# Turning the normalised rows by DMA quarters and VectorE instead of TensorE, in the projection stage of a two-layer decoder step

## The diff under test

Tile 0 is turned as before. Tiles 1 to 8 are read back from `y_all` once their store has landed, in four DMA transfers of 128 KB. Quarter j holds the columns 256j to 256j+255 and goes to partitions 32j to 32j+31 of the tile's own buffer `o`, in pieces of 1 KB. VectorE then turns the 32x32 blocks of the whole tile with one instruction into `xT`, in the layout that TensorE and ScalarE produced before. VectorE turns tile t+1 within its turn t, ahead of the mean and variance of tile t+2. The SyncE queue issues the read-back of tile t+1 at the head of its turn t. The eight transposes and two copies of each of the tiles 1 to 8 are gone, and so are the waits that kept the two PSUM banks free for them.

```diff
--- before.py
+++ after.py
@@ -132,6 +132,21 @@
 
 
 
+QUARTERS = 4
+
+
+def load_quartered(eng, dst, src, sem):
+
+    width = src.shape[1] // QUARTERS
+    for j in range(QUARTERS):
+        eng.dma_start(dst[j * UNIT:(j + 1) * UNIT, :, :], src[:, j * width:(j + 1) * width].rearrange("(i t) f -> t i f", t=UNIT)).then_inc(sem, 16)
+
+
+def quarters_turned(dve, dst, src):
+
+    return dve.transpose(dst.rearrange("p c (i t) -> p i c t", t=UNIT), src.rearrange("p i (a c) -> p i c a", a=UNIT))
+
+
 def layer_norm_steps(dve, st, x, stats, mv, rstd_in, hold):
 
     st.did(dve.bn_stats(stats[:, 0, :], x[:, 0:512]))
@@ -323,7 +338,8 @@
         gains, mp_loaded, ml_loaded, zeroed, started = (ph.sem(n) for n in ("gains", "mp_loaded", "ml_loaded", "zeroed", "started"))
         ln_steps, added, var_ready, sqrt_done, scale_ready, normed, gained, o_ready = (
             ph.sem(n) for n in ("ln_steps", "added", "var_ready", "sqrt_done", "scale_ready", "normed", "gained", "o_ready"))
-        turned, xT_ready, z_done, z_ready = (ph.sem(n) for n in ("turned", "xT_ready", "z_done", "z_ready"))
+        turned, xT_first, xT_ready, z_done, z_ready = (ph.sem(n) for n in ("turned", "xT_first", "xT_ready", "z_done", "z_ready"))
+        quartered = ph.sem2("quartered")
         squares, ms_ready, sd_ready, n_steps, lat_ready, lat_done, cT_out, kr_out = (
             ph.sem(n) for n in ("squares", "ms_ready", "sd_ready", "n_steps", "lat_ready", "lat_done", "cT_out", "kr_out"))
         q_done, q_out, k_done, k_out, v_done, v_out, r_steps, rope_out, qt_done, qT_out = (
@@ -344,6 +360,9 @@
 
         assert nc.sbuf_base <= FIXED_TOP - 2048, nc.sbuf_base
 
+        def in_quarters(t):
+            return o[:, t % 2, :].rearrange("p (i n) -> p i n", i=QUARTERS)
+
         def is_chunk(u):
             return 0 <= u < TP
 
@@ -372,7 +391,7 @@
                     sp.wait_ge(q_stored, 16 * TP)
                     sp.wait_ge(normed, NT)
                     first.load_qk(sp, d, 0)
-                    sp.wait_ge(turned, 2 * NT)
+                    sp.wait_ge(xT_ready, LAST)
                     for s in range(2):
                         sp.wait_ge(y_kept[s], 16 * len(range(s, NT, 2)))
                     first.load_qk(sp, d, 1)
@@ -383,6 +402,10 @@
                 def keep(t):
                     sp.wait_ge(o_ready, t + 1)
                     sp.dma_start(d["y_all"][rows(t)], o[:, t % 2, :]).then_inc(y_kept[t % 2], 16)
+
+                def back_in_quarters(t):
+                    sp.wait_ge(y_kept[t % 2], 16 * (t // 2 + 1))
+                    load_quartered(sp, in_quarters(t), d["y_all"][rows(t)], quartered[t % 2])
 
                 load(0)
                 if not entry:
@@ -414,6 +437,8 @@
                     u = t - 1
                     if t + 3 < NT:
                         load(t + 3)
+                    if t + 1 < NT:
+                        back_in_quarters(t + 1)
                     if is_chunk(u):
                         latents_stored(u, P)
                     if t < TP:
@@ -492,16 +517,10 @@
 
             @block.tensor
             def _(pe):
-                def rows_turned(t):
-                    u = t - 2
-                    pe.wait_ge(o_ready, t + 1)
-                    if u >= 0:
-                        pe.wait_ge(q_out, 2 * u + 2)
-                        pe.wait_ge(k_out, 2 * u + 2)
-                    elif t:
-                        pe.wait_ge(xT_ready, 2 * t)
+                def first_rows_turned():
+                    pe.wait_ge(o_ready, 1)
                     for c in range(KC):
-                        last = pe.transpose(f[4 + c // 4][:, (c % 4) * P:(c % 4 + 1) * P], o[:, t % 2, c::KC], ident[:, :])
+                        last = pe.transpose(f[4 + c // 4][:, (c % 4) * P:(c % 4 + 1) * P], o[:, 0, c::KC], ident[:, :])
                         if c % 4 == 3:
                             last.then_inc(turned, 1)
 
@@ -511,8 +530,10 @@
                     if half == 0:
                         if t == 0:
                             pe.wait_ge(w_loaded[n], 16)
-                        if n == 0:
-                            pe.wait_ge(xT_ready, 2 * t + 2)
+                        if n == 0 and t == 0:
+                            pe.wait_ge(xT_first, 2)
+                        elif n == 0:
+                            pe.wait_ge(xT_ready, t)
                         if c >= ZB:
                             pe.wait_ge(z_ready, c - ZB + 1)
                     for k in range(4 * half, 4 * half + 4):
@@ -523,7 +544,7 @@
 
                 def samples_projected(n):
                     c = NZ * LAST + n
-                    pe.wait_ge(xT_ready, 2 * LAST + 2)
+                    pe.wait_ge(xT_ready, LAST)
                     pe.wait_ge(z_ready, c - ZB + 1)
                     for k in range(KC):
                         for j in range(SGROUPS):
@@ -619,10 +640,7 @@
 
                 def inside(u):
                     pe.wait_ge(s_out, u + 1)
-                    if u + 2 < NT:
-                        pe.wait_ge(xT_ready, 2 * (u + 2) + 1)
-                    else:
-                        pe.wait_ge(q_out, 2 * u + 2)
+                    pe.wait_ge(q_out, 2 * u + 2)
                     for h in range(NH):
                         last = pe.matmul(f[4][:, h * VX:(h + 1) * VX], sm[:, h, :], vx[:, h, :], start=True, stop=True)
                     last.then_inc(intra_done, 1)
@@ -630,10 +648,7 @@
                 def carried(u):
                     if u:
                         pe.wait_ge(st_out, u)
-                    if u + 2 < NT:
-                        pe.wait_ge(xT_ready, 2 * (u + 2) + 2)
-                    else:
-                        pe.wait_ge(k_out, 2 * u + 2)
+                    pe.wait_ge(k_out, 2 * u + 2)
                     for i in range(2):
                         last = pe.matmul(f[5][:, i * 2 * VX:(i + 1) * 2 * VX], qTm[:, i, :], state[:, i, :], start=True, stop=True)
                     last.then_inc(inter_done, 1)
@@ -647,7 +662,7 @@
                 if not entry:
                     pe.wait_ge(added, 1)
                     kept_busy(pe, f[0][:, :], ident, 4)
-                rows_turned(0)
+                first_rows_turned()
                 for t in range(NT + 1):
                     u = t - 1
                     part(t, 0)
@@ -662,7 +677,7 @@
                         latents_turned(u)
                     part(t, 2)
                     if t == LAST:
-                        pe.wait_ge(xT_ready, 2 * NT)
+                        pe.wait_ge(intra_out, TP - 1)
                         kept_busy(pe, f[4][:, :], ident, 2)
                     if is_chunk(u):
                         gates_turned(u)
@@ -684,8 +699,6 @@
                     if is_chunk(u):
                         scores(u)
                     part(t, 6)
-                    if t + 1 < NT:
-                        rows_turned(t + 1)
                     part(t, 7)
                     if u == LAST:
                         state_turned()
@@ -739,6 +752,12 @@
                     TT(o[:, s, :], o[:, s, :], g[:, :], ALU.mult).then_inc(gained, 1)
                     dve.wait_ge(gained, t + 1)
                     TT(o[:, s, :], o[:, s, :], b[:, :], ALU.add).then_inc(o_ready, 1)
+
+                def rows_turned(t):
+                    dve.wait_ge(quartered[t % 2], 16 * QUARTERS * len(range(2 - t % 2, t + 1, 2)))
+                    if t >= 2:
+                        dve.wait_ge(z_done, NZ * (t - 1))
+                    quarters_turned(dve, xT[:, t % 2], in_quarters(t)).then_inc(xT_ready, 1)
 
                 def mean_squares(u):
                     dve.wait_ge(squares, 2 * u + 2)
@@ -918,6 +937,8 @@
                         latents_out(u)
                         gate_rows(u)
                         keys_out(u)
+                    if t + 1 < NT:
+                        rows_turned(t + 1)
                     if t + 2 < NT:
                         sum_and_variance(t + 2)
                     if is_chunk(u):
@@ -957,13 +978,16 @@
                     act.wait_ge(scale_ready, t + 1)
                     if t >= 2:
                         act.wait_ge(y_kept[s], 16 * (t // 2))
-                        act.wait_ge(turned, 2 * (t - 2) + 2)
+                        if t > 2:
+                            act.wait_ge(xT_ready, t - 2)
+                        else:
+                            act.wait_ge(turned, 2)
                     act.activation(o[:, s, :], base[:, s, :], ACT.Identity, bias=shift[:, s:s + 1], scale=rs[:, s:s + 1]).then_inc(normed, 1)
 
-                def rows_turned_out(t):
+                def first_rows_out():
                     for n in range(2):
-                        act.wait_ge(turned, 2 * t + n + 1)
-                        act.activation(xT[:, t % 2, 4 * n:4 * n + 4, :], f[4 + n][:, :].rearrange("p (c n) -> p c n", c=4), ACT.Copy).then_inc(xT_ready, 1)
+                        act.wait_ge(turned, n + 1)
```

(5 more changed lines are left out.)

## The program it belongs to

```python
hp = layer_norm(x_prompt, ln0_g, ln0_b)          # entry; later layers read layer_norm(..., ln2_g, ln2_b) of the layer before
...
z = jnp.einsum('bld,dn->bln', x, w_in)           # x: normalised rows, w_in: 1024 x 2216
sizes = [CONV_WIDTH] * 3 + [Q_RANK, KV_RANK, QK_ROPE] + [MLSTM_WIDTH] * 4 + [MLSTM_HEADS] * 2
...
out = layer_norm(DN_ALPHA * h1 + moe + ple, ln2_g, ln2_b)
```

## Baseline

| what | value |
|---|---|
| median of 3 executions | 2411.34 us (2411.22 to 2417.43) |
| span of the profiled execution | 2410.7 us |
| TensorE matmul busy | 2259.3 us (94%) |
| VectorE busy | 1159.3 us (48%) |
| ScalarE busy | 730.1 us (30%) |
| transposes of `o` on TensorE | 144 in the two layers, median 273 ns each |
| TensorE busy, 60 to 240 us | 30.00 of 30.00 us in each slice |

### Profiler output for the unedited kernel

One profiled execution on the slowest core, in us unless ns is written; L12 is line 12 of the kernel. 1 busy time (PEld: TensorE's weight loads), 2 busy tenths in 40 slices (PEclk: granted clock), 3 DMA queues, 4 the chain that ended last, 5 costly groups with the idle time before them and its releaser, 6 DMA issues. The chain is left out here.

```text
span 2410.7 us, 39658 instructions
## 1 busy us (share of the span) xinstructions
PE 2259.3 (94%) x14524; PEld 1160.4 (48%) x14524; DVE 1159.3 (48%) x2954; ACT 730.1 (30%) x1454; POOL 337.2 (14%) x514
## 2 busy tenths in 40 slices
PE   7999998989999999999699999898989999999986
PEld 3555555657455433333255555455655544333323
DVE  3454545665786322222345554566658752222226
ACT  2555554543211111000145555544423111100012
POOL 1021006830000300000100000297000030000011
PEclk9999999999999999999899999999999999999998
DMA  9567127643510969999753321566324156999976
GB/s 341 171 247 260 60 58 195 186 98 119 194 57 5 368 246 372 406 420 420 273 178 94 123 77 53 149 199 147 130 74 150 32 206 273 360 374 409 420 302 248
DMA packets 229642, 511.87 MB, mean 212 GB/s; under 512 B 60614, under 2 KB 138382, under 8 KB 204088
## 3 DMA queue, kind: packets, MB, share of 16 engines
q1 hardware_dynamic: 181192, 385.63, 44.4%
q0 software_dynamic: 27136, 85.62, 10.1%
q10 hardware_dynamic: 21120, 38.07, 4.2%
HBM read 382.90 MB, written 126.32 MB: 211 GB/s over the span
## 5 line engine op out<-in xcount | busy, mean ns | idle before, releaser
L519 PE MATMUL pj_zp<-pj_w,pj_xT 128*128 128x512 f32 (+1 forms) x1280 | 503.0, 539 | 9.1 <-DMA pj_w<-in_w_in 9.1
L519 PEld LDWEIGHTS pj_zp<-pj_w,pj_xT 128*128 128x128 f32 x1280 | 224.6, 191 | 206.8 <-issue 190.7
L2353 PE MATMUL op_bank<-ex_wgu,h 128*32 128x512 f32 x2688 | 297.1, 594 | 4.6 <-DMA ex_wgu<-in_e_up 4.6
L2176 PE MATMUL op_bank<-op_wout,op_hT 128*128 128x512 f32 x512 | 226.8, 601 | 1.5 <-DVE op_hT L2645 1.5
L2900 DVE TENSOR_TENSOR ex_h<-ex_sil,op_bank 128x256 f32<-128x256 f32 x42 | 17.7, 421 | 368.7 <-ACT ex_sil L2544 368.7
L2353 PEld LDWEIGHTS op_bank<-ex_wgu,h 128*32 128x32 f32 x2688 | 84.7, 110 | 191.9 <-issue 188.8
L2373 PE MATMUL op_bank<-ex_wd,ex_hT 128*32 128x512 f32 x1344 | 156.3, 606 | 8.7 <-DMA ex_wd<-in_e_down 7.2
L2176 PEld LDWEIGHTS op_bank<-op_wout,op_hT 128*128 128x128 f32 x512 | 97.3, 193 | 118.9 <-issue 116.4
L2544 ACT ACTIVATE ex_sil<-op_bank 128x256 f32<-128x256 f32 x42 | 16.1, 384 | 426.6 <-PE op_bank L2353 426.6
L1276 ACT ACTIVATE at_p<-at_s,at_nmx 128x640 f32<-128x640 f32 (+7 forms) x128 | 94.9, 741 | 159.0 <-DVE at_nmx L1239 158.6
L2248 PE MATMUL op_bank<-op_wpg,op_hT 128*128 128x512 f32 x256 | 112.7, 593 | 0.0
(11 more groups left out here) (496 smaller groups left out, 3471.2 us busy)
## 6 DMA issues: line engine op xcount, KB each, us to landing
ex_wgu<-in_e_gate SPq DMA_DIRECT2D x64, 1024.0 KB, 11.5
ex_wgu<-in_e_up SPq DMA_DIRECT2D x64, 1024.0 KB, 14.8
ex_wd<-in_e_down SPq DMA_DIRECT2D x64, 1024.0 KB, 18.4
h<-scratch_XR SPq DMA_DIRECT2D x42, 512.0 KB, 17.0
scratch_XR<-pj_zero POOLq DMA_DIRECT2D x38, 512.0 KB, 7.7
pj_w<-in_w_in SPq DMA_DIRECT2D x8, 2048.0 KB, 18.0
pc_ckv<-in_cache_ckv SPq DMA_DIRECT2D x200, 64.0 KB, 2.1
cv_cch<-scratch_Z POOLq DMA_DIRECT2D x48, 256.0 KB, 4.2
```

The costliest lines, as they stand in the source:

```text
L519: last = pe.matmul(zp[c % ZB][:, 0:cn], xT[:, t % 2, k, :], w[:, k, c0:c0 + cn], start=(k == 0), stop=(k == KC - 1), skip_group_check=True)
L2176: last = pe.matmul(op[n][:, :], hT[:, t, c, :], wout[:, c, n * 512:(n + 1) * 512], start=(c == 0), stop=(c == KC - 1))
L2353: last = pe.matmul(gu[q % 2][part], xT[q % 2][:, c, part], wgu[s][:, :, c, :], start=(c == 0), stop=(c == KC - 1), skip_group_check=True)
```

## Measured

Run time stayed within half a per cent, up by 0.42%.

| | before | after |
|---|---|---|
| median | 2411.28 us (2408.77 to 2417.43) | 2421.14 us (2420.18 to 2424.16) |
| span of the profiled execution | 2410.7 us | 2420.3 us |
| TensorE matmul busy | 2259.3 us (94%) | 2251.4 us (93%) |
| VectorE busy | 1159.3 us | 1189.8 us |
| ScalarE busy | 730.1 us | 713.0 us |

The ratio of the times is 1.0042, with a 95% interval of 1.0025 to 1.0058. The changed kernel is slower by some 10 us.

What follows compares the result with a forecast made beforehand. TensorE was taken to bound the stage. Saved transposes, late heads, lower clock and delayed later read-backs summed as -12.2 + 17.4 + 4 + 1 = +10, about 2421 us, range 2406 to 2434.

Steps and rivals of the forecast that it cites:

- Steady turns: Tiles 2 to 8 of both layers: removing eight transposes, 0.87 us together, from TensorE saves 14 x 0.87 = 12.2 us.
- The chain at the head: Head of each stage: tile 1's late read-back delays VectorE, ScalarE, then TensorE's chunk 4, to near 55.4 and 1229 us.
- Its size: Head of each stage: tile 1's late data lose 7.6 us in layer 0 and 9.8 in layer 1, 17.4 together.
- The clock: Head of each stage: a gap of about 8 us may leave TensorE at the lower clock, estimated 2 us a layer.
- Later read-backs under the zero stores: Layer 0: GpSimd's zero stores may delay some read-backs after tile 1's, 1 us more.
- The strongest rival: Stage heads: read-back lands with chunk 4's weights, only 12 to 14 us saved count, 2398 us; over 0.3% faster: chance 0.1.

## Review

### Why the prediction was right

The kernel became slower because the data of tile 1, the first tile to be read back in each layer, land too late. That cost 21.7 us at the heads of the two stages, against 12.4 us saved in all their later turns. (The head of a stage is the stretch from its first matmul, in layer 0 from the start of the program, to TensorE's transposes of the queries and keys of tile 0, which stand behind tile 0's last chunk, chunk 4, and the first matmuls of tile 1.) With tile 1 left to TensorE, and tiles 2 to 8 read back and turned by VectorE, the kernel took 2401.7 us, 0.9956 of before (0.9939 to 0.9973). The full change took 2421.1 us, 1.0042 of before.

Point by point, with what the prediction said:

- **Steady turns.** It said that TensorE bounds the stage, that eight transposes take 0.87 us of it, and that 14 of them save 12.2 us. The turn shortened from 40.21 to 39.33 us in both layers, 12.4 us in sum. TensorE did not wait for a turned tile from tile 2 on.
- **The chain at the head.** It said that SyncE reaches the read-back late, that VectorE waits for it ahead of tile 2's variance, that ScalarE's root and the eviction of chunk 2 hang on that, and TensorE's chunk 4 on the eviction. The trace shows this chain link by link in layer 0: data at 51.6, turn to 53.6, variance to 55.2, root at 55.26, eviction from 55.37, chunk 4 at 56.09. Forecast was 55.4.
- **Its size.** It put the loss of the heads, apart from the clock, at 7.6 and 9.8 us. Chunk 4 came 8.3 us later in layer 0 (56.09 against 47.8) and 9.7 us later in layer 1 (12.9 less the 3.3 by which that stage began later). That this fits so well is partly luck. The landing took 4.6 us from the last issue in layer 0 (47.02 to 51.62) and 4.1 in layer 1 (1220.92 to 1224.99), not the 2.4 of a plain 384 KB store. VectorE's turn took 2.02 us, not 1.4. Against that, SyncE issued the load of tile 3 earlier than in the trace of before, by 1.8 us in layer 0 (44.80 against 46.61) and by 2.2 us in layer 1 counted from the stage's first matmul, which the prediction could not know. Its sums are also a little off: from its own terms the data would land at 51.0 us in layer 0, not 51.4, and the heads would lose 7.2 and 9.5 us, 16.7 together and not 17.4.
- **The clock.** It guessed 2 us a layer, without a row for the size. The stretch from chunk 4 to the transposes of queries and keys grew from 5.72 us to 7.18 and 7.96, that is 1.5 and 2.2 us, at a granted clock of 0.50 at first. With the gap filled by matmuls to its end the stretch was 5.71 and 5.72 us again, at a clock of 1.00.
- **Later read-backs under the zero stores.** It put 1 us on them. VectorE did wait for two later ones in layer 0, 4.24 and 0.93 us, but TensorE waited for neither, so this term was zero.

The strongest rival was that the read-back lands with the weights of chunk 4 and only the saving counts. It failed on the landing: TensorE was through with chunk 3 at 46.6 us and the data landed at 51.6. What that rival would have been worth is seen in the kernel without any read-back, which leaves the tiles unsorted: it took 2397.3 us, against the 2398 named for the rival.

Of the 21.7 us, the order of VectorE's work accounts for 6.7: with the variance and scale of tile 2 ahead of the turn the heads lost 15.0 us and the kernel took 2415.4 us. The read-back was issued 1.5 and 2.6 us later in that kernel's profile than in the changed kernel's, so the order may well be worth more. Those 15.0 us are the late data themselves. TensorE waited 6.1 and 6.7 us for the turned tile and then ran four matmuls in 6.4 and 5.4 us instead of 3.43. That makes 17.7 us, less 1.7 us for tile 1's own transposes, which are gone, and 0.9 us of shorter waits ahead of it in layer 1. Issuing the read-back ahead of the page table brought the data 3.1 us forward in layer 0 and 2.5 us in layer 1, yet the heads shortened by only 3.4 us in sum, for the stretch behind the shorter waits took longer (8.7 us in each layer, at a granted clock of 0.50 for most of it).

VectorE cannot take TensorE's place here on the tile as it lies. The Trainium skill says in "VectorE: DVE Perf Modes", section "The three transpose paths", that VectorE transposes separate blocks of 32x32 and not a whole 128x128 tile. The kernel's four transfers bring each quarter of the columns to the 32 partitions where VectorE's blocks need it, and their landing was the price. On the clock, the Trainium skill's "TensorE: Matmul & The Clock Gate", section "Part 1: The HAM clock gate (the "warmup" mystery)", says that a gate sets the rate by how busy TensorE has been, to one of two values. This case's trace agrees: the granted clock fell from 1.00 to 0.50 in the gap, and with the gap filled it stayed at 1.00.

What stays open: no run put the variance ahead of the turn, the early issue and TensorE's filling together. How the lower clock's length follows from the gap was not measured. Why the four transfers took 4.6 and 4.1 us to land, and 3.4 us (45.11 to 48.50) when issued ahead of the load of tile 3, was not separated into the load beside them and the small pieces.

### What to carry to other kernels

A detour through DRAM that is free in steady state may still have to be paid for the first tile, where too little work lies ahead of it to hide it. Here 14 turns of 0.87 us did not pay for two heads. Read the place of the first issue in the queue's program, follow who waits behind the waiting engine in order (VectorE's variance, ScalarE's root, an eviction, a PSUM bank), and keep the old path for the first tile where that chain is late. The gaps ahead of chunk 4 here, 3.4 to 11.8 us long, cost more than their length: behind each of them the granted clock was 0.50 for some microseconds, and a stretch of 5.7 us took 7.2 to 8.8.

### What the runs showed of the hardware

- One 32x32-block transpose instruction over 128 partitions and 1,024 float32 elements, read with a stride of eight elements, took 2.02 us, where a product of two such tiles took 1.23 us. The Trainium skill's "Vector Engine (DVE) Microarchitecture Reference", section "3.8 The reshape front-end and per-opcode configuration", describes the transpose as sustaining one element per cycle and lane. This form took 1.97 ns an element for each lane against the product's 1.20, so here it ran slower than a plain pass, and the measured time is the one to count with. Whether the stride or the type does it was not tried.
- The first four read-backs of 128 KB, in pieces of 1 KB, landed 4.6 us (layer 0) and 4.1 us (layer 1) after the last of them was issued, beside a 512 KB load. Over the first 100 us the median was 6.7 us from issue to landing.
- Behind an idle stretch of 3.65 us on TensorE, which followed 7 us of filling matmuls, the granted clock fell after the matmuls had begun again: 0.93 in the two microseconds in which chunk 4 started, 0.50 in the next two. In layer 1, behind 3.42 us without a matmul, it had fallen by the time they began (0.98, then 0.50). With no idle stretch it stayed at 1.00.
- The length of the idle stretch did not order what came behind it. From the start of chunk 4 to the transposes of queries and keys, which takes 5.7 us at a granted clock of 1.00, layer 0 took 7.5 us behind 3.65 us idle, 8.7 behind 5.83 and 7.2 behind 9.47. Layer 1 took 8.8 us behind 3.42 us idle, 8.7 behind 9.16 and 8.0 behind 11.80.
